# Prompt attention with three banks for turned probabilities and one for outputs

### What does this kernel compute?

```python
def masked_softmax(s, mask):
    s = jnp.where(mask, s, NEG_INF)
    e = jnp.where(mask, jnp.exp(s - jnp.max(s, axis=-1, keepdims=True)), 0.0)
    return e / jnp.maximum(jnp.sum(e, axis=-1, keepdims=True), 1e-30)
...
    # in nsa_attend
    o_cmp, p_cmp = attend_shared(q, ck, cv, cend[None, :] <= qpos[:, None])
...
    o_sel = attend_gathered(q, k_sel, v_sel, kpos <= qpos[None, :, None, None])
...
    o_win, _ = attend_shared(q, kw, vw, wmask)
    o = gn[..., 0:1] * o_cmp + gn[..., 1:2] * o_sel + gn[..., 2:3] * o_win
```

### Which lines change?

One of the two output banks becomes a third bank for turned groups, so group q uses bank q % 3 and waits until group q - 3 has been copied out, instead of q - 2. All values go to the one output bank that is left, and the values of each "sel" unit wait until the outputs of the group before have been copied out, instead of those of two groups before. On TensorE all of a unit's groups are turned before the scores of unit u + 3, instead of half before and half after. On ScalarE all of a unit's copies stand before exp(u + 2), and on VectorE before divide(u + 1) and both parts of lower(u + 3). Which engine copies a group stays with q % 2.

```diff
@@ -1403,8 +1403,8 @@
         cmx = sb(ctx, "cmx", [P, 2, 8])
         ctotal = sb(ctx, "ctotal", [P, 2, 8])
         s_banks = banks(ctx, 4)
-        tp = banks(ctx, 2)
-        out = banks(ctx, 2)
+        tp = banks(ctx, 3)
+        out = banks(ctx, 1)[0]
         ck_both, cv_both = both[0], both[1][0:BOTH]
         window_in, cv_in, win_out = sem("window_in"), sem("at_cv_both"), sem("win_out")
         score, lowered, expd, divided, normed, pt, pv, out_kept, chain = (
@@ -1506,44 +1506,41 @@
                                                  tile_position=(HD * h, 0))
                         last.then_inc(score, 1)
 
-                def turn(u, half):
+                def turn(u):
                     t, _, kind = units[u]
                     for n, (h, b0, b1) in enumerate(groups(u)):
-                        if n // 2 != half:
-                            continue
                         q = first_group[u] + n
                         if kind == "cmp":
                             pe.wait_ge(c_normed, t + 1)
                         else:
                             pe.wait_ge(normed, 2 * plain(u) + h + 1)
-                        if q >= 2:
-                            pe.wait_ge(kept[q % 2], q // 2)
+                        if q >= 3:
+                            pe.wait_ge(kept[(q - 3) % 2], (q - 3) // 2 + 1)
                         for b in range(b0, b1):
                             at = slice((b - b0) * P, (b - b0 + 1) * P)
                             if kind == "cmp":
                                 src = cs[:, t % 2, 2 * b:2 * b + 2].rearrange("p h n -> p (h n)")
-                                last = pe.transpose(tp[q % 2][0:BOTH, at], src, ident[:])
+                                last = pe.transpose(tp[q % 3][0:BOTH, at], src, ident[:])
                             else:
-                                last = pe.transpose(tp[q % 2][:, at], probs[u % RING][:, h, b * P:(b + 1) * P], ident[:])
+                                last = pe.transpose(tp[q % 3][:, at], probs[u % RING][:, h, b * P:(b + 1) * P], ident[:])
                         last.then_inc(pt, 1)
 
                 def values(u):
                     t, g, kind = units[u]
                     if kind == "cmp":
                         return
-                    o_ps = out[g % 2]
                     for q in range(first_group[u + 1] - 2, first_group[u + 1]):
                         pe.wait_ge(kept[q % 2], q // 2 + 1)
                     if kind == "sel":
                         if u == 1:
                             pe.wait_ge(cv_in, 32)
-                        if t or g >= 2:
-                            pe.wait_ge(out_kept, G * t + g - 1)
-                        pe.matmul(o_ps[:, 0:P], cv_both[:], c_turned[:, t % 2, g], start=True, stop=False, skip_group_check=True)
+                        if t or g:
+                            pe.wait_ge(out_kept, G * t + g)
+                        pe.matmul(out[:, 0:P], cv_both[:], c_turned[:, t % 2, g], start=True, stop=False, skip_group_check=True)
                     k0 = 0 if kind == "sel" else max(t - 4, 0)
                     for b in range(blocks(u)):
                         for h in range(2):
-                            last = pe.matmul(o_ps[HD * h:HD * h + HD, 0:P], vtok[:, k0 + b, int(kind == "win"), HD * h:HD * h + HD],
+                            last = pe.matmul(out[HD * h:HD * h + HD, 0:P], vtok[:, k0 + b, int(kind == "win"), HD * h:HD * h + HD],
                                              turned[:, u % 2, h, b], start=False, stop=kind == "win" and b == blocks(u) - 1,
                                              tile_position=(0, HD * h), skip_group_check=True)
                     last.then_inc(pv, 1)
@@ -1551,18 +1548,17 @@
                 for u in range(3):
                     scores(u)
                 for u in range(len(units)):
-                    turn(u, 0)
+                    turn(u)
                     if u + 3 < len(units):
                         scores(u + 3)
-                    turn(u, 1)
                     if u > 0:
                         values(u - 1)
                 values(len(units) - 1)
 
-            def keep(eng, copy, which, u, half):
+            def keep(eng, copy, which, u):
                 for n, (h, b0, b1) in enumerate(groups(u)):
                     q = first_group[u] + n
-                    if q % 2 != which or n // 2 != half:
+                    if q % 2 != which:
                         continue
                     eng.wait_ge(pt, q + 1)
                     if units[u][2] == "cmp":
@@ -1576,7 +1572,7 @@
                         elif v >= 1:
                             eng.wait_ge(pv, plain(v - 1) + 1)
                         dst, r = turned[:, u % 2, h, b0:b1, :], P
-                    copy(dst.rearrange("p b c -> p (b c)"), tp[q % 2][0:r, 0:(b1 - b0) * P]).then_inc(kept[which], 1)
+                    copy(dst.rearrange("p b c -> p (b c)"), tp[q % 3][0:r, 0:(b1 - b0) * P]).then_inc(kept[which], 1)
 
             @block.scalar
             def _(act):
@@ -1597,15 +1593,14 @@
                 def keep_out(u):
                     t, g, _ = units[u]
                     act.wait_ge(pv, plain(u) + 1)
-                    act.copy(oT[:, g, t * P:(t + 1) * P], out[g % 2][:, 0:P]).then_inc(out_kept, 1)
+                    act.copy(oT[:, g, t * P:(t + 1) * P], out[:, 0:P]).then_inc(out_kept, 1)
 
                 exp(0)
                 exp(1)
                 for u in range(len(units)):
-                    keep(act, act.copy, 1, u, 0)
+                    keep(act, act.copy, 1, u)
                     if u + 2 < len(units):
                         exp(u + 2)
-                    keep(act, act.copy, 1, u, 1)
                     if u > 0 and units[u - 1][2] == "win":
                         keep_out(u - 1)
                 keep_out(len(units) - 1)
@@ -1663,13 +1658,11 @@
                     lower(u, 0)
                 divide(0)
                 for u in range(len(units)):
-                    keep(dve, dve.tensor_copy, 0, u, 0)
+                    keep(dve, dve.tensor_copy, 0, u)
                     if u + 1 < len(units):
                         divide(u + 1)
                     if u + 3 < len(units):
                         lower(u + 3, 0)
-                    keep(dve, dve.tensor_copy, 0, u, 1)
-                    if u + 3 < len(units):
                         lower(u + 3, 1)
```

### What did one profiled run look like?

One profiled execution on the slowest core, in us unless ns is written; L12 is line 12 of the kernel. 1 busy time (PEld: TensorE's weight loads), 2 busy tenths in 40 slices (PEclk: granted clock), 3 DMA queues, 4 the chain that ended last, 5 costly groups with the idle time before them and its releaser, 6 DMA issues. The chain is left out here.

```text
span 2214.8 us, 38450 instructions
## 1 busy us (share of the span) xinstructions
PE 2118.7 (96%) x14076; PEld 1962.7 (89%) x14076; DVE 929.5 (42%) x1958; ACT 551.1 (25%) x1151; POOL 611.8 (28%) x531
## 2 busy tenths in 40 slices
PE   7999999988989999799999988999999999999998
PEld 6999999965855767599999878999999999999997
DVE  4111111186336676455661346563333333333335
ACT  5002211122326655222030332221111111111112
POOL 2233322245224444412212322212212122121220
PEclk9999999999979999899999999999999999999999
DMA  6212222394323000544212432110211112111121
GB/s 199 55 47 62 72 90 93 127 262 151 90 62 136 1 2 1 142 146 146 85 39 67 191 120 62 46 49 29 67 31 55 48 33 62 33 53 48 33 62 78
DMA packets 206648, 175.77 MB, mean 79 GB/s; under 512 B 25867, under 2 KB 186348, under 8 KB 205963
## 3 DMA queue, kind: packets, MB, share of 16 engines
q1 hardware_dynamic: 197450, 152.96, 22.7%
q10 hardware_dynamic: 4448, 11.81, 1.5%
q0 software_dynamic: 4640, 9.61, 1.5%
HBM read 147.02 MB, written 27.39 MB: 79 GB/s over the span
## 5 line engine op out<-in xcount | busy, mean ns | idle before, releaser
L152 POOL TENSOR_TENSOR tail_w_lo<-mem_last_slot,tail_w_hi 128x1024 fp32r<-128x1024 f32 (+1 forms) x94 | 183.3, 1950 | 689.8 <-ACT tail_w_hi L140 689.8
L191 PE MATMUL ff_psum<-tail_hi,tail_w_hi 128*128 128x352 f32 x1056 | 341.2, 323 | 1.0 <-PEq L2112 1.0
L192 PE MATMUL ff_psum<-tail_lo,tail_w_hi 128*128 128x352 f32 x1056 | 338.5, 321 | 0.0
L193 PE MATMUL ff_psum<-tail_hi,tail_w_lo 128*128 128x352 f32 x1056 | 338.2, 320 | 0.0
L191 PE MATMUL bank<-mix_hi,in_w_hi 128*128 128x352 f32 x840 | 271.9, 324 | 1.3 <-issue 1.3
L192 PE MATMUL bank<-mix_lo,in_w_hi 128*128 128x352 f32 x840 | 270.0, 321 | 0.0
L193 PE MATMUL bank<-mix_hi,in_w_lo 128*128 128x352 f32 x840 | 269.9, 321 | 0.0
L140 ACT CAST tail_w_hi<-mem_last_slot 128x1024 fp32r<-128x1024 f32 (+1 forms) x94 | 81.2, 863 | 509.3 <-PE ff_psum L193 433.4
L191 PEld LDWEIGHTS ff_psum<-tail_hi,tail_w_hi 128*128 128x128 f32 x1056 | 198.1, 188 | 2.0 <-issue 1.5
L192 PEld LDWEIGHTS ff_psum<-tail_lo,tail_w_hi 128*128 128x128 f32 x1056 | 198.4, 188 | 0.1
L193 PEld LDWEIGHTS ff_psum<-tail_hi,tail_w_lo 128*128 128x128 f32 x1056 | 197.9, 187 | 0.0
(11 more groups left out here) (394 smaller groups left out, 3822.2 us busy)
## 6 DMA issues: line engine op xcount, KB each, us to landing
in_raw<-w_in SPq DMA_DIRECT2D x70, 256.0 KB, 3.2
mem_last_slot<-w_gate SPq DMA_DIRECT2D x44, 256.0 KB, 3.2
mem_last_slot<-w_up SPq DMA_DIRECT2D x44, 256.0 KB, 3.3
mem_last_slot<-w_down SPq DMA_DIRECT2D x80, 128.0 KB, 2.2
gate_kept<-x_first ACTq DMA_DIRECT2D x16, 528.0 KB, 2.7
uv<-gate_kept SPq DMA_DIRECT2D x16, 528.0 KB, 4.6
mem_ring<-cache_mem_v SPq DMA_DIRECT2D x8, 1024.0 KB, 13.2
mem_ring<-cache_mem_k SPq DMA_DIRECT2D x7, 1024.0 KB, 7.0
```

What stands on the lines that cost most here:

```text
L152: pool.tensor_tensor(lo, raw, hi.bitcast(F32), ALU.subtract).then_inc(self.split, 1)
L191: pe.matmul(out, hi, x_hi, start=k == 0, stop=False)
L192: pe.matmul(out, hi, x_lo, start=False, stop=False)
L193: last = pe.matmul(out, lo, x_hi, start=False, stop=k == len(terms) - 1)
```

### What were the times without the change?

| | before |
|---|---|
| time, median of 3 | 2216.21 us (2214.37 to 2217.53) |
| profiled execution, span | 2214.8 us |
| TensorE matmul busy, share of the span | 2118.7 us, 96% |
| VectorE | 929.5 us, 42% |
| ScalarE | 551.1 us, 25% |
| GpSimd | 611.8 us, 28% |
| prompt attention | about 632 to 890 us of the span |

### What did the forecast say?

TensorE was taken to set the pace for the late query tiles, between 632 and 890 us. The terms 4 + 2 - 2 = 4 us gave 2212 us, between 2207 and 2218.

### Did it help?

Change in run time: +0.26%.

The changed kernel took 2224.24 us, median of 7 runs (2222.23 to 2228.18), and the kernel before 2217.53 us in its 7 (2214.37 to 2219.76). The ratio on record is 1.0026, 95% interval 1.0016 to 1.0037 (the two medians alone give 1.0030): a little slower, where 2212 us and a gain had been forecast.

What follows compares the result with a forecast made beforehand.

Steps and rivals of the forecast that it cites:

- a unit's fourth group waits for its first group's copy, which is then mostly done: TensorE's turns in the late query tiles: with a third bank this wait was given no cost.
- the third bank: Turned groups waiting for a bank to be copied out, 690 to 889 us: about 4 of 6.1 us removed.
- the output bank: Single output bank: a turn and a unit's scores stand between the copy's start and its next use, so nothing added.
- fewer changes of tile shape: Tiles 4 to 7, 12 units: 0.17 us before the values' weight load falls away after a second turn, about 2 us.
- the way to a slower kernel: Later division and score lowering make all 32 late units wait some 0.3 us, 10 us: about 2221 us; slower 0.12.
- the second head's later turns: No scores before them now; GpSimd ends that head later, so a short wait in some units, 2 us in all.

Runs made afterwards that it cites:

- the two slowest kernels: Changed kernel with the old order of copies, 2227.75 us; kernel before with the change's order but two banks each for turned groups and outputs, 2240.64 us.

### Why was the prediction wrong?

**The main cause.** The change puts a unit's four groups of turns one behind the other, but there are three banks, so the fourth group waits until the first has been copied out. In a unit of five blocks whose first group ScalarE copies, that bank is taken for 1.42 us from the unit's first turn on, and the nine turns up to the fourth group fill only 0.96 us. The changed kernel took 2224.24 us; with the first head's short group turned ahead of its long one (which also gives each copying engine one long and one short group) it took 2214.84 us, against 2217.5 to 2218.0 us for the kernel before, and the four late query tiles went from 160.5 to 150.5 us.

**The step that failed** was "a unit's fourth group waits for its first group's copy, which is then mostly done". The wait was seen, but put at nothing. The trace of before had all that was needed:

```profile
834.63 0.53 PEld L1527 LDWEIGHTS bank<-ident,probs 128*128 128x128 f32 x5 [0.17 <-issue]
...
835.32 0.58 ACT L1579 COPY uv<-bank 128x512 f32<-128x512 f32 x1 [0.31 <-PE bank L1527]
```

A run of five turns loads its weights in 0.53 us, 0.107 us for each, so the fourth group is reached after 9 x 0.107 = 0.96 us; the first group's copy begins 835.32 - 834.63 = 0.69 us after the unit's first turn and takes 0.58 us, so it ends at 1.27 us. "Mostly" left out a wait in most of the late units, 10 us in all, which is more than the whole gain that was forecast.

**The matmul rows show about half of such a wait, the weight loads' rows all of it.** Before the tenth turn of a unit of five blocks the matmul row shows 0.22 us of idle time and the weight load's row 0.43 us. The turns up to the scores take 1.65 us with the wait and 1.24 us without: 0.41 us. In units of seven blocks the matmul row shows nothing and the weight load's row 0.21 us, and the period was 4.39 us against 4.20 us without the wait: 0.19 us. A turn is drawn 0.27 us long and the next normally starts 0.107 us after it; the rest of the last turn before a wait is drawn as busy, though no other turn starts in it. Over the late tiles the fourth groups' waits for copies come to 6.9 us by the matmul rows and to 13.2 us by the weight loads'; with the short group first they are 1.0 and 2.1 us, and the tiles are 10.0 us shorter. The Trainium skill ("TensorE: Matmul & The Clock Gate", section "Step-by-step: what each phase is for") says that the end of one matmul overlaps the start of the next, and that a single one cannot hide that end. The rows fit this, 0.27 us drawn against 0.107 us from start to start, but the drawn ends are modelled, so no run here tests it.

**What was right: the third bank.** It was to remove about 4 us of waits where turns follow each other without scores in between. With the three banks and the one output bank, but the scores between a unit's two halves of turns as before, the kernel took 2214.64 us, 3.3 us less than the kernel before beside it, and the late tiles took 3.6 us less.

**What was right: the output bank.** It was to add nothing, and with the bank change alone nothing was lost.

**What was only in part right: fewer changes of tile shape.** Two microseconds were expected for the 12 units in which window values had followed a second turn. With the short group first, 9 of those 12 are 0.12 to 0.17 us shorter than before (3.91 to 3.76 us in tile 4), and the weight load of their values stands without the 0.17 us of idle time in front of it. In tile 7 two of the others are 0.04 us longer. But six of the 16 units with selected values lost 0.04 to 0.06 us each (4.14 to 4.18 us in tile 4), perhaps since their compressed values now follow scores of another tile shape instead of turns of nearly their own, which no run shows, and two waits for copies, 1.0 us together by the matmul rows, are left in tiles 5 and 7. Turning in one go without the long waits (150.5 us for the late tiles) is worth no more than three banks with the scores between the halves (150.4 us). The Trainium skill ("TensorEngine Tiling (Array Packing)", section "Key Properties") says that a change of tiling mode drains the engine. The trace agrees only in part: 0.17 us of idle time stand before the weight load of values that follow a turn, but none is shown where they follow scores, which is a change of tile shape too.

**What did not come: the way to a slower kernel.** The later division and lowering were to make every late unit wait some 0.3 us, 10 us in all, for about 2221 us (the sum gives 2220: 2216 + 10 - 6). The kernel did become slower, but not in this way: with division, lowering and exp left as late as the change puts them, and only the order of two groups altered (and with it who copies them), the loss was gone: 2214.84 us. With them put back in their old places, and the turns still in one go, the kernel took 2227.75 us. That the measured 2224.24 us is near this figure is luck.

**What stays open: the second head's later turns.** They were put at 2 us. The matmul rows of the late tiles show 0.6 us of waits for GpSimd, the weight loads' rows some 0.33 us before the second head's first turn in five units, 1.6 us in all. In two of these five a longer wait for a copy follows and hides it. So the size is about right, but no run takes its cost apart.

The sum would have been right for the kernel with the short group first: about 4 won on the banks, next to nothing on the order; that kernel gained 3.1 us against the kernel before beside it. The change's own order of groups added 10 us to it.

### What carries over to other kernels?

When n pieces go through m buffers in one go and n is larger than m, work out when piece m + 1 is reached and when the first buffer is free again (here 0.96 and 1.42 us), from the durations in the rows, and read such a wait off the weight loads' rows and not off the matmuls'; the word "mostly" hides a wait that comes back in every period. Before asking for a further buffer, look at the order: the smallest piece first, so that its buffer is drained behind the largest ones, brought back 10 us without any memory. Or keep work that needs no buffer between the pieces, as the kernel before did with the scores: with the third bank that was worth the same (150.4 and 150.5 us for the late tiles).

### What did the runs show of the hardware that had not been expected?

A wait of TensorE that the matmul row shows with 0.22 us and the weight load's row with 0.43 us cost 0.41 us of the period, and one that the matmul row does not show and the weight load's row shows with 0.21 us (units of seven blocks) 0.19 us. The time from a unit's first turn to the reuse of its first bank was 1.42 us where ScalarE copied it, whether the third group waited for the copy or the fourth, and about 1.5 us where VectorE did and had nothing else in front. In the profiled executions of the two slowest kernels the granted clock fell to its lower level (1.2 GHz) for 3.4 us each, behind waits of 1.41 and 0.39 us in one and of 1.44 us in the other; scores there took 3.46 instead of 1.99 us and 2.88 instead of 1.56 us. Copies of 512 columns took 0.59 us on ScalarE and 0.69 us on VectorE, by the mean over the changed kernel's late tiles:

```profile
L1575 ACT COPY uv<-bank 128x512 f32<-128x512 f32 x40 | 23.0, 586 | 26.4 <-PE bank L1525 26.4
```

```profile
L1575 DVE COPY uv<-bank 128x512 f32<-128x512 f32 x32 | 21.3, 689 | 9.5 <-PE bank L1525 9.2
```

(groups of one shape: engine, operation, tiles, count | busy us, mean ns | idle time before).
